# Sample value products in 32-column stationaries on separate output partitions

**Profile.** How to read it: one execution, slowest core, us unless ns; L and a number is a source line. 1 busy time by engine, 2 the same in 40 slices (tenths; PEclk the granted TensorE clock), 3 DMA queues, 4 the chain that set the end, 5 groups by cost and what they waited for, 6 DMA issues and landing times.

```text
span 718.0 us, 12479 instructions
## 1 busy us (share of the span) xinstructions
PE 649.2 (90%) x4740; PEld 589.1 (82%) x4740; DVE 357.4 (50%) x759; ACT 248.6 (35%) x539; POOL 175.0 (24%) x187
## 2 busy tenths in 40 slices
PE   2989999999999999999898789999999899736992
PEld 2688999899898999999898789565589899736992
DVE  1955455555545444445576664221157531592762
ACT  5553343433434324325121233221113332735310
POOL 3613011010100400002477780101012222465000
PEclk9799999999999999999999999999999999968997
DMA  8069462562521762332499967354524320323111
GB/s 240 20 166 344 150 205 56 182 193 71 183 52 46 237 211 82 89 78 71 122 297 316 320 185 223 105 181 142 163 75 110 89 67 24 90 59 87 44 46 60
DMA packets 105545, 98.42 MB, mean 137 GB/s; under 512 B 6355, under 2 KB 93703, under 8 KB 105200
## 3 DMA queue, kind: packets, MB, share of 16 engines
q1 hardware_dynamic: 101872, 71.64, 34.8%
q0 software_dynamic: 3568, 25.99, 10.1%
q10 hardware_dynamic: 48, 0.01, 0.0%
HBM read 90.31 MB, written 26.14 MB: 162 GB/s over the span
## 4 chain that ended last, share of the span: by engine, by line
PE 70%; DVE 10%; DMA 5%; ACT 3%; issue 3%; SPq 3%; POOL 3%; POOLq 0%; DVEq 0%; ACTq 0%
PE pj L790 47%; PE tr L782 5%; PE pv L740 4%; PE pv L926 3%; PE sc L893 3%; DMA kv_b<-in_cache_b_kv_dram 3%; PE sc L901 2%; PE pv L744 2%; DVE yT L1687 1%; DVE w_lo L1315 1%; POOL prod L623 1%; PE sc L790 1%; PE sc L898 1%; DMA x_in<-in_x_prompt_dram 1%; DVE xT L1688 1%
## 5 line engine op out<-in xcount | busy, mean ns | idle before, releaser
L790 PE MATMUL pj<-h_hi,w_hi 128*128 128x260 f32 x1088 | 323.8, 298 | 31.4 <-DVE w_lo L1315 11.0
L790 PE MATMUL pj<-h_lo,w_hi 128*128 128x260 f32 x1088 | 313.4, 288 | 0.0
L790 PE MATMUL pj<-h_hi,w_lo 128*128 128x260 f32 x1088 | 313.1, 288 | 0.0
L790 PEld LDWEIGHTS pj<-h_hi,w_hi 128*128 128x128 f32 x1088 | 211.3, 194 | 47.1 <-issue 29.3
L790 PEld LDWEIGHTS pj<-h_lo,w_hi 128*128 128x128 f32 x1088 | 211.6, 194 | 0.0
L790 PEld LDWEIGHTS pj<-h_hi,w_lo 128*128 128x128 f32 x1088 | 211.2, 194 | 0.0
L1315 DVE TENSOR_TENSOR w_lo<-w_raw,w_hi 128x1024 fp32r<-128x1024 f32 (+1 forms) x76 | 92.9, 1227 | 59.1 <-ACT w_hi L1061 58.6
L1061 ACT ACTIVATE w_hi<-w_raw 128x1024 fp32r<-128x1024 f32 (+2 forms) x84 | 81.5, 972 | 96.1 <-PE pj L790 40.0
L1322 DVE COPY probT<-tr 128x256 f32<-128x256 f32 (+3 forms) x56 | 27.3, 488 | 52.6 <-PE tr L782 52.6
L623 POOL TENSOR_TENSOR prod<-kv_a,qbc 128x512 f32<-128x512 f32 x24 | 33.8, 1434 | 18.6 <-DMA kv_b<-in_cache_b_kv_dram 13.6
L1413 DVE TENSOR_TENSOR zsil<-zsil,pj 128x260 f32<-128x260 f32 x12 | 4.6, 422 | 50.0 <-ACT zsil L1136 50.0
(11 more groups left out here) (328 smaller groups left out, 952.5 us busy)
## 6 DMA issues: line engine op xcount, KB each, us to landing
w_raw<-in_w_in_dram SPq DMA_DIRECT2D x52, 512.0 KB, 4.6
kv_a<-in_cache_a_kv_dram SPq DMA_DIRECT2D x64, 256.0 KB, 3.4
out_dram<-in_cache_b_kv_dram POOLq DMA_DIRECT2D x16, 1022.0 KB, 10.1
qbc<-q_dram SPq DMA_DIRECT2D x8, 640.0 KB, 5.7
kv_b<-in_cache_b_kv_dram SPq DMA_DIRECT2D x32, 128.0 KB, 3.1
w_raw<-in_w_out_dram SPq DMA_DIRECT2D x8, 512.0 KB, 4.0
w_raw<-in_w_ple_gate_dram SPq DMA_DIRECT2D x8, 512.0 KB, 4.2
x_in<-in_x_prompt_dram SPq DMA_DIRECT2D x4, 512.0 KB, 6.2
```

The costliest lines, as they stand in the source:

```text
L790: ins = nc.tensor.matmul(out, w[:, k0, :], x[:, c_x, lo:hi], start=first and i == 0, stop=last and i == 2)
```

**Starting point.**

| | us |
|---|---|
| three runs: median (lowest to highest) | 720.85 (720.31 to 722.61) |
| the profiled execution, device time | 720.05 |
| its span, first to last instruction | 718.0 |
| TensorE busy with matmuls | 649.2 (90%) |
| VectorE, ScalarE, GpSimd busy | 357.4, 248.6, 175.0 |
| mean granted TensorE clock | 0.955 |

**Computes.**

```python
# branch A, per sample
s = jnp.einsum("nqhd,nkhd->nhqk", q, k).astype(jnp.float32) * ATTN_SCALE
...
p = jax.nn.softmax(s, axis=-1)
return jnp.einsum("nhqk,nkhd->nqhd", p, v).astype(q.dtype)
# branch B, per group g and sample; the groups are added with softmax weights
o = jnp.einsum("nhqj,nqjhd->nqhd", e, vg)
```

**Patch.** The stationary of a value product gets 32 columns, and each page and each key group gets 32 output partitions of its own. For branch A, `s` is split into `q, i = divmod(s, 4)`: the stationary holds four samples by 8 heads, the bank is `pv[q]`, and page `p` writes partitions `32p` to `32p + 31`. For branch B the stationary stays as it is, and group `g` writes partitions `32g` to `32g + 31` of the bank `sc[1]`. Pages and groups are no longer summed in PSUM; the selector product of `sample_channels` sums them, since `row_q` and the new `row_b` have a one for each page's and each group's rows. There are two masked copies of 128 partitions instead of one of 64, one of 96 instead of 32, and eight selector matmuls for branch A instead of four.

```diff
+QUAD = 4
-    add("row_b", (np.arange(32)[:, None] // BH == np.arange(DEC)) * 1.0)
-    add("head_a", (np.arange(64)[:, None] % AH == np.arange(AH)) * 1.0)
-    add("head_b", (np.arange(32)[:, None] % BH == np.arange(BH)) * 1.0)
+    add("row_b", (np.arange(96)[:, None] % 32 // BH == np.arange(DEC)) * 1.0)
+    add("row_q", (i[:, None] % 32 // AH == np.arange(QUAD)) * 1.0)
+    add("head_a", (i[:, None] % AH == np.arange(AH)) * 1.0)
+    add("head_b", (np.arange(96)[:, None] % BH == np.arange(BH)) * 1.0)
...
-        pTa = sb("pTa", [P, PAGES, DEC, DEC, AH])
+        pTa = sb("pTa", [P, PAGES, DEC, QUAD, AH])
-        os_a, os_b = sb("os_a", [DEC * AH, AW]), sb("os_b", [DEC * BH, BO])
+        os_a, os_b = sb("os_a", [P, 2, AW]), sb("os_b", [BG * DEC * BH, BO])
...
+            q, i = divmod(s, QUAD)
             for p in range(PAGES):
-                nc.tensor.matmul(pv[0][0:DEC * AH, :], pTa[:, p, s, :, :].rearrange("p s h -> p (s h)"), kv_a[s % 2][:, p, :],
-                                 start=s == 0 and p == 0, stop=False)
+                nc.tensor.matmul(pv[q][32 * p:32 * p + 32, :], pTa[:, p, s, :, :].rearrange("p s h -> p (s h)"), kv_a[s % 2][:, p, :],
+                                 start=i == 0, stop=p > 0 and i == QUAD - 1)
             for g in range(BG):
                 n = SLOTS[g]
-                last = nc.tensor.matmul(pv[1][0:DEC * BH, 0:BO], pTb[0:n, g, s, :, :].rearrange("p s h -> p (s h)"), kv_b[s % 2][0:n, g, :],
-                                        start=s == 0 and g == 0, stop=False)
+                last = nc.tensor.matmul(sc[1][32 * g:32 * g + 32, 0:BO], pTb[0:n, g, s, :, :].rearrange("p s h -> p (s h)"), kv_b[s % 2][0:n, g, :],
+                                        start=s == 0, stop=False)
...
-            nc.tensor.matmul(pv[0][0:DEC * AH, :], d_a[:, :], stv[:, 0:ROUNDS_A, :], start=False, stop=True)
+            for q in range(2):
+                nc.tensor.matmul(pv[q][0:32, :], d_a[:, 32 * q:32 * q + 32], stv[:, 0:ROUNDS_A, :], start=False, stop=True)
...
-                last = nc.tensor.matmul(pv[1][0:DEC * BH, 0:BO], d_b[:, g, :], stv[:, r0:r0 + 2, :], start=False, stop=g == BG - 1)
+                last = nc.tensor.matmul(sc[1][32 * g:32 * g + 32, 0:BO], d_b[:, g, :], stv[:, r0:r0 + 2, :], start=False, stop=True)
...
-                nc.tensor.matmul(pv[0][:, cc * DEC:(cc + 1) * DEC], os_a[:, cc * P:(cc + 1) * P], cst("row_a", 64), start=True, stop=True)
+                for q in range(2):
+                    at = cc * DEC + q * QUAD
+                    nc.tensor.matmul(pv[0][:, at:at + QUAD], os_a[:, q, cc * P:(cc + 1) * P], cst("row_q"), start=True, stop=True)
...
-            V.tensor_tensor(heads(os_a[:, :], AH), heads(pv[0][0:DEC * AH, :], AH), cst("head_a", 64).unsqueeze(2).to_broadcast([64, AH, HD]), ALU.mult).then_inc(S["s_osm"], 1)
+            for q in range(2):
+                V.tensor_tensor(heads(os_a[:, q, :], AH), heads(pv[q][:, :], AH), cst("head_a").unsqueeze(2).to_broadcast([P, AH, HD]), ALU.mult).then_inc(S["s_osm"], 1)
```

More of the change, by code:

```diff
@@ L751, in sample_end @@
             stv = st[:, :, :].rearrange("s (r j) c -> s j r c", j=3)[:, 2]
-            nc.tensor.matmul(pv[0][0:DEC * AH, :], d_a[:, :], stv[:, 0:ROUNDS_A, :], start=False, stop=True)
+            for q in range(2):
+                nc.tensor.matmul(pv[q][0:32, :], d_a[:, 32 * q:32 * q + 32], stv[:, 0:ROUNDS_A, :], start=False, stop=True)
             for g in range(BG):
                 r0 = ROUNDS_A + 2 * g
-                last = nc.tensor.matmul(pv[1][0:DEC * BH, 0:BO], d_b[:, g, :], stv[:, r0:r0 + 2, :], start=False, stop=g == BG - 1)
+                last = nc.tensor.matmul(sc[1][32 * g:32 * g + 32, 0:BO], d_b[:, g, :], stv[:, r0:r0 + 2, :], start=False, stop=True)
             last.then_inc(S["s_os"], 1)
         def sample_channels(pe):
-            pe.wait_ge(S["s_osm"], 2)
+            pe.wait_ge(S["s_osm"], 3)
             for cc in range(AW // P):
-                nc.tensor.matmul(pv[0][:, cc * DEC:(cc + 1) * DEC], os_a[:, cc * P:(cc + 1) * P], cst("row_a", 64), start=True, stop=True)
+                for q in range(2):
+                    at = cc * DEC + q * QUAD
+                    nc.tensor.matmul(pv[0][:, at:at + QUAD], os_a[:, q, cc * P:(cc + 1) * P], cst("row_q"), start=True, stop=True)
             for cc in range(BO // P):
-                last = nc.tensor.matmul(pv[0][:, 32 + cc * DEC:32 + (cc + 1) * DEC], os_b[:, cc * P:(cc + 1) * P], cst("row_b", 32), start=True, stop=True)
+                last = nc.tensor.matmul(pv[0][:, 32 + cc * DEC:32 + (cc + 1) * DEC], os_b[:, cc * P:(cc + 1) * P], cst("row_b", 96), start=True, stop=True)
             last.then_inc(S["s_ot"], 1)
@@ L1592, in sample_selves @@
                 rows = lambda b, g0, g1, n, h: b[0:n, g0 * DEC * h:g1 * DEC * h].rearrange("p (g s h) -> p g s h", s=DEC, h=h)
-                out_of_turn(*[(pTa[:, :, s, s, :], lambda b, s=s: rows(b, 0, PAGES, P, AH)[:, :, s, :]) for s in range(DEC)])
+                out_of_turn(*[(pTa[:, :, s, s % QUAD, :], lambda b, s=s: rows(b, 0, PAGES, P, AH)[:, :, s, :]) for s in range(DEC)])
                 out_of_turn(*[(pTb[:, 0:2, s, s, :], lambda b, s=s: rows(b, 0, 2, P, BH)[:, :, s, :]) for s in range(DEC)],
@@ L1632, in _ @@
             heads = lambda b, n: b.rearrange("r (h d) -> r h d", h=n)
-            V.tensor_tensor(heads(os_a[:, :], AH), heads(pv[0][0:DEC * AH, :], AH), cst("head_a", 64).unsqueeze(2).to_broadcast([64, AH, HD]), ALU.mult).then_inc(S["s_osm"], 1)
-            V.tensor_tensor(heads(os_b[:, :], BH), heads(pv[1][0:DEC * BH, 0:BO], BH), cst("head_b", 32).unsqueeze(2).to_broadcast([32, BH, HD]), ALU.mult).then_inc(S["s_osm"], 1)
+            for q in range(2):
+                V.tensor_tensor(heads(os_a[:, q, :], AH), heads(pv[q][:, :], AH), cst("head_a").unsqueeze(2).to_broadcast([P, AH, HD]), ALU.mult).then_inc(S["s_osm"], 1)
+            V.tensor_tensor(heads(os_b[:, :], BH), heads(sc[1][0:BG * DEC * BH, 0:BO], BH), cst("head_b", 96).unsqueeze(2).to_broadcast([96, BH, HD]), ALU.mult).then_inc(S["s_osm"], 1)
             dve.wait_ge(S["s_ot"], 1)
```

**Outcome.** Faster: a run takes 1.6% less time than it did.

The changed kernel takes 709.25 us (median of four runs, 707.91 to 711.54) against 720.91 us for the kernel before on the same chip: a ratio of 0.9838 with a 95% interval of 0.9804 to 0.9872. That is 11.7 us less, where 6.05 us was forecast. The profiled execution took 708.19 us, with a span of 706.0 us against 718.0.

What follows compares the result with a forecast made beforehand. TensorE's own list was taken as the bound. 7.35 + 0.5 + 1.47 - 1.7 - 0.59 - 0.98 = 6.05 us off 720.05 gave 714.0, plus 0.8 for the median: 714.8 us, range 705 to 724.

Steps and rivals of the forecast that it cites:

- the rival of full overlap: Value products: all four pages stream at once, two steps instead of eight, 3.14 us saved a sample, 704.2 us; chance 0.13.
- What bounds the kernel, and what a product costs: Value products: TensorE's own list bounds them; 0.43 us a page, 0.21 a group instruction, 0.14 a shape change, 5.10 a sample.
- The staircase: Value products: neighbouring pages overlap by one instruction, five steps instead of eight; 1.47 us saved a sample; chance 0.50.
- if starts stay in order, B1 waits behind A2: Pages, two instructions each: the second page's first (B1) can run only beside the first page's second (A2).
- What is late next: Samples 5 to 7: SP's queue delivers sample 7's values late, a 2.4 us wait; samples 5 and 6 save only 0.5 us.
- the cover of 0.5 us: Before sample 7: its values land 0.5 us before TensorE takes them, counted as the gain of samples 5 and 6.
- The clock: Behind the wait before sample 7: the clock falls to the 1.2 GHz level, 1.7 us lost; other bound 0.
- What is added: Extra work: `sample_end` +0.59 us, `sample_channels` +0.98 us; one more masked copy of 0.61 us, covered by 0.6 us.
- The own values: `sample_end`, the new token's products: two products instead of one, +0.86 us, groups gain 0.27 us, together +0.59 us.
- no overlap: Value products: fp32 products hold the whole moving path, only the shape change goes; +0.7 us, 721.6 us; chance 0.21.
- price for a change of quarter: Value products: each of 42 quarter changes drains the array; at 0.13 us each +6.2 us, 727.0 us; chance 0.16.

Runs made afterwards that it cites:

- One quarter: The changed kernel with all pages and groups writing partitions 0 to 31 again: 724.42 us, ratio 1.0038 to the kernel before.
- The blocked order of pages: The changed kernel on two quarters, with pages 0 and 1 on quarter 0, then 2 and 3 on quarter 1, instead of alternating: 711.89 us.
- the experiment without the wait: The changed kernel without the transfers of sample 7's values, its products reading sample 5's: 696.51 us, ratio 0.9626 to the kernel before.
- spread evenly: The changed kernel with the eight samples' value products spread over the six projections at half-tile borders: 701.11 us, ratio 0.9704 to the kernel before.
- at the tile borders: The evenly spread kernel with a sample at each tile border, two at half tiles, and sample 6's weight tile behind sample 7's values: 698.64 us.

**Why the prediction was right, and where it was not.**

The sign and the range (705 to 724 us) held; the mechanism did not. What happened is the rival of full overlap, which had a chance of 0.13 and whose own price, 704.2 us, lies outside the range. The time came back into the range because terms on the other side were mis-sized too, and that was luck. From the two profiled executions (12.0 us between them, 6.05 forecast): samples 0 to 4 gave 8.35 us more than forecast; samples 5 and 6 gave 0.5 less; from sample 7 to the next projection 2.4 us was lost where 1.8 was forecast; sample 0 started 1.6 us later, and the rest gave 0.3. The forecast of 714.8 us is 5.6 us above the median.

*What bounds the kernel, and what a product costs*: right. One quarter gives 4.96 us a sample, the 5.10 less the 0.14 us of the shape change.

*The staircase*: wrong, and the largest error. The step that failed is "if starts stay in order, B1 waits behind A2". A sample saves 3.14 us, the full-overlap rival to the hundredth, and samples 0 to 4 gave 15.7 us instead of 7.35. The loads of sample 0 agree: all eight of the pages go out within 0.16 us, where before they came 0.43 us apart, then those of the groups in pairs.

```profile
450.40 0.16 PEld L743 LDWEIGHTS pv<-kv_a,pTa 128*32 128x32 f32 x8
450.86 0.12 PEld L747 LDWEIGHTS sc<-kv_b,pTb 128*32 128x32 f32 x2 [0.30 <-issue]
451.29 0.12 PEld L747 LDWEIGHTS sc<-kv_b,pTb 128*32 128x32 f32 x2 [0.31 <-issue]
```

In the matmuls' own timeline, behind sample 7, a product of line 756 starts before one of line 747 that stands ahead of it in the program and writes another quarter:

```profile
502.83 1.06 PE L756 MATMUL pv<-st,d_a 8*32 8x512 f32 x1
503.25 0.63 PE L747 MATMUL sc<-kv_b,pTb 32*32 32x256 f32 x1
```

The blocked order of pages, which costs nothing (1.85 us against 1.84), shows the same by its time. The Trainium skill, TensorE: Matmul & The Clock Gate, Part 3, has matmuls start in program order; here the measurement decides against it for products of different quarters. Its 2.38x for three column tiles is in the direction of what was found: 3.55 us on one quarter against 1.00 on four.

*What is late next*: the mechanism was right. From sample 4 to sample 7 the queue sets the time; the cover of 0.5 us that I counted as a gain was eaten by a group transfer of 3.7 us instead of 3.2. Faster samples make the wait longer (5.2 us before sample 7 instead of 2.4, and 1.0 before sample 5, which I held not to be late) but end the stage no sooner.

*The clock*: right in kind, mis-sized. I charged 1.7 us, from a row where the clock was back 3.5 us behind the wait. Here it stayed at 0.50 from the start of sample 7 (500.12) to 512.0 us, and the experiment without the wait puts 5.3 us on it. Behind this wait stood not projections but value products and the own values of eight rows; that this is why it took longer is a guess that no run tests. Part of the low clock may belong to the stage and not to the wait, since it also came without one (one quarter; the kernel before without sample 7's transfers). At the full clock the stretch from sample 7 to the next projection would have given 3.2 us (12.57 before, 9.38 in the kernel without sample 7's transfers), where the terms of the prediction without the clock gave -0.1: the loss at the clock hid that sample 7 and the own values were mis-sized as well.

*What is added*: from the selector products to the next projection it is 0.9 us more, 0.6 us more at the full clock (3.33 us in the kernel without sample 7's transfers, 2.71 before); 0.98 was priced. The masked copies were covered, as priced: in the kernel without sample 7's transfers, where the clock was full, the selector products follow the 18 projection matmuls without a gap (500.04). The own values were priced at 2.41 + 0.59 = 3.0 us; at the full clock, in the kernel with the filled wait, they took 1.9 us (502.84 to 504.78). The likely reason is that here too quarters ran side by side: with one quarter, branch A's part and branch B's stood one behind the other (1.72 us, and 2.32 mostly at the low clock).

*Rivals*: no overlap measured 2.1 us (0.4 to 5.1) above the kernel before, where +0.7 was worked out; the low clock that its profiled execution met is the likely difference, if there is one. No price for a change of quarter shows: alternating or blocked, the pages take 1.84 or 1.85 us.

**What to carry to other kernels.**

Small products that don't depend on each other belong on different quarters of the output partitions, and if a later product sums rows anyway, the sum costs little there (0.6 to 0.9 us here, against 15.7 won in five samples). Before making a stage faster, work out when its inputs land: here 5.2 us of the gain became a wait, and behind it the low clock took another 5. It then pays more to place the faster work where its inputs are (spread evenly 8.1 us below the changed kernel, at the tile borders 10.6) than to make it faster still: two quarters were as good as four within 2 us. And one profiled execution is not enough to judge a clock by: a low stretch also came in a kernel without the new products.

**What the runs showed of the hardware that was not expected.**

- Instructions for different column quarters need not start in program order: eight fp32 instructions of 512 columns on four quarters took 1.00 us, on one 3.55, and on two 1.84 with pages alternating and 1.85 with pages in blocks.
- The clock fell within a wait of 5.2 us and stayed at 0.50 until 512.0, for 12 us of work after the wait: 7 us of narrow products, then projections. With the wait filled by 42 unused matmuls, sample 7 ran at 1.00. In the one-quarter kernel the clock fell 7 us behind a wait of 0.5 us, within the own values. In the kernel before without sample 7's transfers it fell at about 526 us, within the first projection, with no wait since the samples began. What decides was not settled.
